# VectorE makes a scan pass's forget gate one loop pass earlier, ahead of the chunk states

### What is the reference?

```
fg  = lb + (1 - lb) * sigmoid(f_pre)          # forget gate, per key channel
k, log_f = 1 - fg, log(fg)
def step(state, (qc, kc, vc, gc)):             # one chunk of 32 tokens
    bcum = cumsum(gc);  btot = bcum[-1]
    qe, ke = qc * exp(bcum), kc * exp(-bcum)
    att = where(causal, qe @ ke.T, 0)
    o = qe @ state + att @ vc
    kd = kc * exp(btot - bcum)
    state = exp(btot) * state + kd.T @ vc
```

### Which lines change?

`forget(i)` no longer stands at the head of loop pass i. The gate of scan pass i+1 is made in loop pass i, ahead of `states(i-1)`; that of pass 1 is made before the loop, right after `decays(0)`. No instruction is added or taken away, no wait is edited, and the other engines' programs stay as they were.

```diff
             forget(0)
             decays(0)
+            forget(1)
             jobs("e_hi0", ..., {0: lambda: decayed(0)})
...
-                if i < passes:
-                    forget(i)
                 if i < passes:
                     decays(i)
...
                     V.scalar_tensor_tensor(hf[0][:, h, T:512], N0[:, T:512], vc("hg_w", h), hg[:, h, :],
                                            ALU.mult, ALU.mult).then_inc(R["hg_h"], 1)
+                if i + 1 < passes:
+                    forget(i + 1)
                 if 0 < i <= passes:
                     states(i - 1)
```

### Where does the old version spend its time?

One profiled execution on the slowest core, in us unless ns is written; L12 is line 12 of the kernel. 1 busy time (PEld: TensorE's weight loads), 2 busy tenths in 40 slices (PEclk: granted clock), 3 DMA queues, 4 the chain that ended last, 5 costly groups with the idle time before them and its releaser, 6 DMA issues.

```text
span 1484.9 us, 25844 instructions
## 1 busy us (share of the span) xinstructions
PE 1434.0 (97%) x10110; PEld 1267.8 (85%) x10110; DVE 1092.3 (74%) x1686; ACT 736.0 (50%) x980; POOL 7.8 (1%) x21
## 2 busy tenths in 40 slices
PE   7989999999999899999999999899999999999997
PEld 7887889999988789999888768679999899888886
DVE  6784878777856787777777875667777768677776
ACT  5553545444545554444556642645444433454443
POOL 0001000000000000000000000000000000000000
PEclk9999999999999999999999999999999999999999
DMA  7433745554457355455616645055555564645550
GB/s 303 165 126 134 281 156 186 198 196 177 166 206 277 130 181 200 175 177 202 224 57 241 237 170 218 30 227 199 183 185 177 202 245 170 240 176 198 194 198 29
DMA packets 39405, 276.05 MB, mean 186 GB/s; under 512 B 4496, under 2 KB 4624, under 8 KB 6672
## 3 DMA queue, kind: packets, MB, share of 16 engines
q1 hardware_dynamic: 37728, 265.82, 48.7%
q0 software_dynamic: 1008, 7.86, 1.4%
q10 hardware_dynamic: 576, 1.05, 0.2%
HBM read 273.67 MB, written 1.05 MB: 185 GB/s over the span
## 4 chain that ended last, share of the span: by engine, by line
PE 85%; DVE 9%; ACT 3%; issue 2%; DMA 1%; SPq 0%; DVEq 0%; ACTq 0%
PE L L1885 26%; PE D L1885 16%; PE L L2091 15%; PE L L2097 8%; PE N L2091 5%; PE N L2097 3%; DVE wlo L1047 2%; PE D L2091 2%; PE M L1973 1%; PE N L1981 1%; PE D L2394 1%; PE D L2050 1%; ACT whi L518 1%; DVE arena L1124 1%; PE D L2097 1%
## 5 line engine op out<-in xcount | busy, mean ns | idle before, releaser
L1885 PE MATMUL L<-h_all,whi 128*128 128x256 f32 (+1 forms) x1392 | 286.4, 305 | 14.8 <-DVE wlo L1341 7.3
L1047 DVE TENSOR_TENSOR wlo<-raw,whi 128x2048 fp32r<-128x2048 f32 x106 | 242.3, 2287 | 65.3 <-ACT whi L518 64.9
L1885 PEld LDWEIGHTS L<-h_all,whi 128*128 128x128 f32 x1392 | 226.8, 195 | 32.4 <-issue 16.5
L2091 PE MATMUL L<-h_all,whi 128*128 128x512 f32 x992 | 251.6, 394 | 2.2 <-DVE h_all L1096 0.9
L518 ACT ACTIVATE whi<-raw 128x2048 fp32r<-128x2048 f32 x106 | 201.7, 1908 | 96.2 <-PE L L1885 85.2
L1209 DVE TENSOR_TENSOR wlo<-raw,whi 128x2048 fp32r<-128x2048 f32 x96 | 219.7, 2288 | 39.0 <-ACT whi L653 39.0
L2091 PEld LDWEIGHTS L<-h_all,whi 128*128 128x128 f32 x992 | 178.2, 189 | 40.1 <-DVE h_all L1096 5.4
L1885 PE MATMUL L<-h_all,wlo 128*128 128x256 f32 (+1 forms) x696 | 208.6, 300 | 0.0
L653 ACT ACTIVATE whi<-raw 128x2048 fp32r<-128x2048 f32 x96 | 183.0, 1906 | 0.0
L2097 PEld LDWEIGHTS L<-h_all,wlo 128*128 128x128 f32 x992 | 134.8, 190 | 9.4
L1885 PEld LDWEIGHTS L<-h_all,wlo 128*128 128x128 f32 x696 | 135.6, 195 | 3.6
(11 more groups left out here) (340 smaller groups left out, 2382.5 us busy)
## 6 DMA issues: line engine op xcount, KB each, us to landing
raw<-in_units SPq DMA_DIRECT2D x250, 1024.0 KB, 4.8
arena<-in_band POOLq DMA_DIRECT2D x1, 2304.0 KB, 9.2
arena<-in_nax POOLq DMA_DIRECT2D x1, 1536.0 KB, 8.6
t<-in_mem ACTq DMA_DIRECT2D x4, 256.0 KB, 5.9
raw<-in_units SPq DMA_DIRECT2D x4, 256.0 KB, 5.4
x<-in_x SPq DMA_DIRECT2D x1, 1024.0 KB, 9.3
t<-in_ctx POOLq DMA_DIRECT2D x1, 1024.0 KB, 5.2
arena<-in_ctx POOLq DMA_DIRECT2D x1, 1024.0 KB, 6.9
```

The costliest lines, as they stand in the source:

```text
L1047: V.tensor_tensor(wlo[w][:], raw[v % RING][:], whi[w][:].bitcast(FP), ALU.subtract) \
L1885: ins = mm(dst, w[a], h[b], start=start and n == 0, stop=stop and n == 2, skip_group_check=True)
L2091: mm(bank[:], w[0][:, k, part * P:part * P + P], h_all[:, k, 0:512], start=k == 0, stop=False, skip_group_check=True)
```

### How long did it take before?

| what | value |
|---|---|
| median of three runs | 1486.31 us (1486.04 to 1487.64) |
| profiled execution: span from first to last instruction | 1484.9 us |
| TensorE busy | 1434.0 us (97%) |
| VectorE busy | 1092.3 us (74%) |
| ScalarE busy | 736.0 us (50%) |
| mean granted TensorE clock | 0.993 |

### Did it help?

Change in run time: +0.34%.

The changed kernel takes 1492.02 us (median of 7 runs, 1489.61 to 1492.42) against 1486.31 us: a ratio of 1.0034, 95% interval 1.0025 to 1.0043, or +3.7 to +6.4 us on 1486.3. It is slower, as forecast; the time lies within the range, 1.7 us above the predicted 1490.3.

The account below looks back on a forecast made before the run. TensorE was taken to bound most of the program, so only its own waits count: 6.4 us of delay less 1.8 in scan pass 6 gives +4.6, less 0.6 for the clock, +4.0. Forecast 1490.3 us, range 1486.8 to 1493.2.

Parts of the forecast that it names:

- Where TensorE waits: TensorE idles ahead of the first scores (1.70 us), in scan pass 4 (0.36) and scan pass 6 (3.44); only these or new waits count.
- The gate ahead of the loop, +0.5 us: Before the loop, forget(1) ahead of decayed(0) is uncovered: +0.5 us, TensorE's wait for the first scores becomes 2.2 us.
- Loop passes 1 to 3, 0: The early gate falls into VectorE's idle time ahead of the states while TensorE is busy: 0.
- The stall of loop pass 4, 3.7 us: forget(5) waits some 8 us for its sigmoid, holding up the states; TensorE stalls 3.7 us ahead of the output product.
- The copy-out of scan pass 4, +2.1 us: TensorE's wait for VectorE's copy-out of the second half of e_hi1 grows from 0.36 to 2.5 us: +2.1.
- Scan pass 6, -1.8 us: The logarithm of pass 7 no longer waits for VectorE; TensorE's 3.44 us wait falls to 1.7, a gain of 1.8.
- Sum without the clock, +4.6 us: Over the scan, TensorE's delay of 6.4 us less the 1.8 us gained in scan pass 6: +4.6 us.
- The clock, -0.6 us: Lower-clock loss behind the 3.44 us gap goes (-1.7), one behind the 2.2 us gap likely comes (+1.1): -0.6.
- the rival of two uncovered losses: Gap ahead of the first scores and wait in scan pass 4 each lose 1.7 us: +6.3, 1492.6 us; chance 0.15.
- the rival without a new loss: Same stalls, but no gap except the covered one lowers the clock: +2.9, 1489.2 us; chance 0.22.
- That VectorE's order does not matter: With VectorE busy 74% and TensorE 97%, every move on VectorE is hidden: 1486.3 us; chance 0.08.
- the faster case: The sigmoid for forget(5) comes before VectorE would begin the states, so pass 4 has no stall: -3.4, 1482.9 us; chance 0.07.

Follow-up runs that it names:

- forget(5) back: The change with only forget(5) returned to the head of loop pass 5, the six other gates early; 1484.80 us, -1.8 us against the kernel before.
- forget(7) alone: The kernel before with only forget(7) made early, ahead of states(5) in loop pass 6; 1482.94 us, ratio 0.9982.
- gates behind the states: Against the changed kernel: gates of passes 2 to 7 right behind their loop pass's states, forget(1) at its old place, sigmoids late; 1488.49 us.
- control: The kernel before with ScalarE's two backward sigmoids of its pass 4 made earlier, VectorE as before; 1486.24 us, ratio 0.9998.
- early sigmoids: The changed kernel with ScalarE's two backward sigmoids of its pass 4 right after that pass's exponentials; 1484.51 us, -2.2 us against the kernel before.

### Why was the prediction right, point by point?

- *Where TensorE waits.* Right. The three places named, and the one new wait, are all of TensorE's idle time in the scan that changed (a fourth wait, 1.68 us near the scan's end, is the same before and after); the stretch behind the scan kept its length to 0.01 us.
- *The gate ahead of the loop, +0.5 us.* Right: 1.70 to 2.16 us, and 0.44 us of scan when it was put back.
- *Loop passes 1 to 3, 0.* Right. The waits for the logarithm went there too, and the early gates of passes 2, 3, 4 and 6 gave nothing: the runs with forget(5) back and with forget(7) alone differ by those and by the gate of pass 1, and their scans by 0.4 us, the price of the latter.
- *The stall of loop pass 4, 3.7 us.* Right, 3.62. VectorE waited 8.50 us where "some 8" stood.
- *The copy-out of scan pass 4, +2.1 us.* The delay was right, its look was not. Counted from the first gate, TensorE starts there 6.65 us later than before (847.10 - 751.12 against 838.42 - 749.09), where 6.4 were forecast; but 2.9 us lost to the lower clock stand in place of the wait. Without the slow clock the wait is there, 2.66 us, in the run with the gates behind the states.
- *Scan pass 6, -1.8 us.* Right: 3.44 to 1.70, and 1.7 us of scan for that gate alone (155.26 of the control against 153.51).
- *Sum without the clock, +4.6 us.* The scan grew from 155.2 to 160.2 with the clock's losses taken out, +4.9 to +5.0.
- *The clock, -0.6 us.* Not settled. The term is a mean of chances between its bounds of -1.7 and +1.7, and its first part, that the loss behind the 3.44 us gap is saved, rested on one profile. Single profiles give it different values. In the pair shown above it is -1.7: the kernel before lost 1.7 us behind that gap, the changed kernel nothing behind its 2.16 us gap, and its loss behind the 3.62 us gap was covered; hence 3.3 us more in the scan and not 4.9. Against the control, whose 3.44 us gap lost nothing, it is 0. Over all runs the change is +5.0 (+3.7 to +6.4), which is the sum without a clock term; the interval is too wide to tell 0 from -0.6.
- *The number.* That 1490.3 us was forecast and 1492.0 measured says less than the points above: the part up to the first gate, which the change does not touch, spread over 5.6 us in ten profiles, so a microsecond more or less is luck. Of the changed kernel's seven runs the two with a mean granted clock of 0.992 took 1489.61 and 1490.02 us, the five with 0.989 or 0.990 took 1491.43 to 1492.42. So the lower clock goes with the longer runs, but in which part of the kernel it fell is known for the profiled run alone.
- *The rivals.* By its number the rival of two uncovered losses (1492.6 us) lies nearer to the measured median than the forecast does, but the profile does not show its mechanism: the clock is full behind the first gap and from 840.63 us on. What the profile of the scan shows is the rival without a new loss (+2.9 forecast, +3.3 measured). That VectorE's order does not matter is refuted by the two runs that moved forget(5) alone (-1.8 with it back, +6.4 with it early). The condition of the faster case, a sigmoid that is there in time, was not met; where it was made true, with early sigmoids, the change gained 2.2 us.
- *Two signs that were off.* The gate with the 8.50 us of idle time is VectorE's sixth, not its fifth. And the logarithm of pass 5, named as the one that would still wait for its gate, does not wait either: in the table of waits of the changed kernel no logarithm waits for a gate.

What stays open: how often each of these gaps is followed by the lower clock, and so where the last 1 us between +4.0 and +5.0 comes from. One profile a kernel tells whether a gap was followed by it, not how often.

### What carries over to other kernels?

Before an instruction is moved up in an engine's program, look at what it waits for and what it is put ahead of: removing many waits on an engine off the critical path gave nothing in four of seven places and cost 0.5 us in a fifth, and one wait put ahead of work that was ready cost more than the one place that gained. The moment to look for is when the awaited signal is given in the old trace (828.7 us) against when the waiting instruction will now stand at its engine's head (820.3). Where the move is wanted all the same, move the producer into its own engine's idle time first: that turned +5.0 into -2.2 us, and leaving out the one move that had no cover took another 0.4 us off the scan.

### What did the runs show of the hardware?

The lower clock after a gap on TensorE is not a fixed price. Identical gaps, behind identical work, were followed by it in some profiles and not in others: 3.44 us (lost 1.7 us in the kernel before, mean 0.58 over 4.11 us, and as much with forget(5) alone, 0.64 over 4.77 us; nothing in the control, 1.00 over 4.11 us), 2.16 us (0.58 over 4.05 us in the run with forget(5) back, full clock in the changed kernel). The start of the same instruction after 749 us of unchanged program spread over 5.6 us among ten profiles. A wait, in contrast, came out alike to 0.02 us wherever the same one was profiled twice (8.50, 3.62, 3.44, 2.16 and 1.70 us). A single profiled execution therefore places a wait to 0.1 us, but its whole span says little about a change of 0.2%.
